# Rows of the slab products' sources moved 32 bytes into their 2304 bytes, weights left in place

**Trace summary.** How to read it: one execution, slowest core, us unless ns; L and a number is a source line. 1 busy time by engine, 2 the same in 40 slices (tenths; PEclk the granted TensorE clock), 3 DMA queues, 4 the chain that set the end, 5 groups by cost and what they waited for, 6 DMA issues and landing times.

```text
span 2922.0 us, 50391 instructions
## 1 busy us (share of the span) xinstructions
PE 2844.6 (97%) x19731; PEld 2511.7 (86%) x19731; DVE 1841.6 (63%) x2709; ACT 1125.6 (39%) x1937; POOL 488.5 (17%) x518
## 2 busy tenths in 40 slices
PE   8999899999999999999999999999999999999998
PEld 8997799999999889989987777888887777788886
DVE  7874777766655666857576665444578776654444
ACT  4245634322245665322243333222333564432223
POOL 4411214200012443400010001000034221100001
PEclk9999999999999999999999999999999999999999
DMA  4231022232232112322333322333333200133332
GB/s 137 91 94 51 23 65 88 87 94 91 90 103 85 55 50 66 95 93 92 94 108 104 101 85 87 94 100 95 95 99 94 69 6 2 51 95 94 101 94 86
DMA packets 71088, 241.20 MB, mean 83 GB/s; under 512 B 8336, under 2 KB 13456, under 8 KB 70928
## 3 DMA queue, kind: packets, MB, share of 16 engines
q1 hardware_dynamic: 69648, 234.75, 25.9%
q0 software_dynamic: 1280, 4.20, 0.5%
HBM read 231.51 MB, written 2.10 MB: 80 GB/s over the span
## 4 chain that ended last, share of the span: by engine, by line
PE 77%; DVE 13%; issue 5%; ACT 3%; POOL 2%; DVEq 1%; DMA 0%; SPq 0%; ACTq 0%; POOLq 0%
PE ps L280 44%; PE ps L309 21%; DVE conv_acc L356 4%; DVE conv_in L343 1%; DVE conv_acc L353 1%; DVE w_low L239 1%; PE ps L1491 1%; PE ps L1485 1%; POOL sb_run L1816 1%; PE ps L1934 1%; PE ps L1967 1%; PE ps L1512 1%; ACT x_hi L370 1%; PE ps L2347 1%; ACT w_high L234 1%
## 5 line engine op out<-in xcount | busy, mean ns | idle before, releaser
L280 PE MATMUL ps<-x_hi,w_high 128*128 128x264 f32 (+2 forms) x2712 | 698.2, 316 | 17.3 <-DVE x_lo L375 13.2
L280 PE MATMUL ps<-x_hi,w_low 128*128 128x264 f32 (+2 forms) x2712 | 693.1, 314 | 0.0
L280 PE MATMUL ps<-x_lo,w_high 128*128 128x264 f32 (+2 forms) x2712 | 692.6, 314 | 0.0
L234 ACT ACTIVATE w_high<-w_raw 128x1024 fp32r<-128x1024 f32 x426 | 446.6, 1050 | 406.1 <-DMA w_raw<-in_slabs 405.9
L239 DVE TENSOR_TENSOR w_low<-w_raw,w_high 128x1024 fp32r<-128x1024 f32 x346 | 434.5, 1256 | 183.6 <-ACT w_high L234 183.2
L280 PEld LDWEIGHTS ps<-x_hi,w_high 128*128 128x128 f32 x2712 | 445.2, 189 | 54.2 <-issue 11.5
L280 PEld LDWEIGHTS ps<-x_lo,w_high 128*128 128x128 f32 x2712 | 445.0, 189 | 30.8 <-issue 1.0
L280 PEld LDWEIGHTS ps<-x_hi,w_low 128*128 128x128 f32 x2712 | 445.1, 189 | 30.5
L356 DVE SCALAR_TENSOR_TENSOR conv_acc<-conv_in,par,conv_acc 128x528 f32<-128x528 f32 (+1 forms) x320 | 362.8, 1134 | 46.7 <-DVE conv_acc L353 3.7
L459 POOL TENSOR_TENSOR sqa<-sqa,rvar 128x512 f32<-128x512 f32 (+2 forms) x31 | 42.4, 1367 | 1342.8 <-ACT rvar L451 1341.5
L391 DVE TENSOR_TENSOR h<-ps,h 128x512 f32<-128x512 f32 (+1 forms) x120 | 83.3, 694 | 282.8 <-PE ps L280 192.7
(11 more groups left out here) (471 smaller groups left out, 4431.9 us busy)
## 6 DMA issues: line engine op xcount, KB each, us to landing
w_raw<-in_slabs SPq DMA_DIRECT2D x426, 512.0 KB, 3.6
rel_bias<-in_rel POOLq DMA_DIRECT2D x16, 256.0 KB, 2.8
h<-in_x SPq DMA_DIRECT2D x4, 528.0 KB, 7.5
out_y<-h SPq DMA_DIRECT2D x8, 256.0 KB, 2.1
sb_q_swap<-mix_x SPq DMA_DIRECT2D x16, 100.0 KB, 2.2
rel_k_swap<-mix_x SPq DMA_DIRECT2D x16, 96.0 KB, 2.9
mix_b<-mix_x SPq DMA_DIRECT2D x16, 64.0 KB, 2.3
rel_q_swap<-mix_x SPq DMA_DIRECT2D x16, 64.0 KB, 2.4
```

Of the source, the lines that this page charges most:

```text
L234: act.activation(w_high[:, n % RING, :], w_raw[:, n % RING, :], ACT.Copy).then_inc(S("w_hi"), 1)
L280: mm = pe.matmul(ps[:, 2 * tslot + k, 0:n], w, a[:, kb, c:c + n], start=first, stop=fin)
```

**Starting point.**

| what | value |
|---|---|
| time, median of three | 2923.1 us |
| time of the profiled execution | 2923.74 us |
| its span | 2922.0 us |
| mean granted TensorE clock | 0.994 |
| PE busy | 2844.6 us (97%) |
| DVE, ACT, POOL busy | 1841.6, 1125.6, 488.5 us |
| chain of waits, share of PE, of DVE | 77%, 13% |
| chain of waits, share of PE L280, of PE L309 | 44%, 21% |
| matmuls on PE in all | 19,731 |
| of these 512 columns wide in the slab products | 3 x (776 + 576 + 240 + 192) = 5,352 |

**Task.**

```python
h = h + _ssd_mixer(_rmsnorm(h, g), w_in, ...)          # u @ w_in, ..., hg @ w_out
kv = _rmsnorm(h, kv_norm) @ w_kv
q = _rmsnorm(h, sb_norm) @ w_q
h = h + o @ w_o
h = h + (silu(g) * val) @ w_down                       # g, val = causal conv of u @ w_up
...
x = x + chunked_rel_attention(rmsnorm(x, g), w_qkv, rel_bias, w_o)
x = x + gated_deltanet(rmsnorm(x, g), w_in, ..., w_o)
x = x + square(relu(h @ w_up)) @ w_down                # squared_relu_mlp, in both layers
return rmsnorm(x, final_norm)
```

**Modification.** The slice that `padded` hands out begins at element 8 of each row (32 bytes) and not at element 0. The tiles themselves stay where they were, so that nothing else in SBUF moves: the w_high and w_low slabs stay at multiples of 512 bytes, and hg_lo and the inputs of the convolutions stay as well. Rows used to begin at multiples of 2304 bytes from their tile; all reads and writes of these views, by any engine, now lie 32 bytes further on. The number and the shapes of the instructions are the same.

```diff
         def padded(name, n, dt=F32, at=None):
 
             t, at = place(name, [P, n, ROW], dt, at)
-            return t[:, :, 0:LA], at
+            return t[:, :, 8:8 + LA], at
```

**Forecast.** The prediction took TensorE to bound the kernel and added 16 us for the 512-column matmuls and nothing for the pairs: 2923 + 16 = 2939 us, 8 times in 10 between 2920 and 2965.

**Effect.** New time over old: 1.0115, so slower.

| | before | after |
|---|---|---|
| time, median | 2923.27 us (2922.76 to 2925.23) | 2957.48 us (2954.55 to 2959.77) |
| ratio, 95% interval | | 1.0115 [1.0099, 1.0131] |
| span of the profiled execution | 2922.0 us | 2954.4 us |
| PE busy | 2844.6 us | 2879.9 us |
| DVE, ACT busy | 1841.6, 1125.6 us | 1841.9, 1128.0 us |

The change costs 34.2 us, by the ratio 1.15%. The instructions are the same 50,391. VectorE, ScalarE and the clock have hardly moved (0.3 us, 2.4 us and nothing); TensorE is busy 35.3 us longer.

What follows compares the result with a forecast made beforehand.

Steps and rivals of the forecast that it cites:

- TensorE sets the time and only its reading can move it: Whole kernel: TensorE is busy throughout the 512-column stretch; only its reading of the moving rows can move the end.
- a row which no longer begins on 256 bytes pays 2 to 4 ns, 3 by estimate: 512-column matmuls: all begin on 256 bytes now and lose it, 3 ns each, 16 us.
- two records: Within one stage, hg_lo (rows 2112 bytes apart) reads 2 ns slower per matmul than hg_hi (rows 2304 apart).
- The 5,352 matmuls at 3 ns: All matmuls of 512 columns, each losing its 256-byte start: 16 us slower.
- the pairs lose nothing: Paired matmuls of 264 and 258 columns: put at nothing.
- one odd half before and after: Paired matmuls: one half at an odd place both before and after the change, so no cost.
- the sum: Whole kernel: 2923 + 16 = 2939 us, 0.5% slower.
- a collision with the weight loads: TensorE's matmuls: faster would need such a collision at present; chance of faster by over 0.2%: 0.12.
- The even 226.4 ns: L280's 512-column stretch of 300 us: 1325 matmuls, one every 226.4 ns, showing no present collision.

**Where the prediction was right and where it failed.**

**The main cause.** What was lost is TensorE's rate in the slab products, because the source rows no longer lie in the partition as they did against the weights. With sources 32 bytes off the weights' places a 512-column matmul follows the last after 233.3 ns in place of 226.7 (1536 of them in 358.40 us in place of 348.19). Moving the weights by the same 32 bytes as the sources brought all of it back (348.21 us for the 1536, 2924.9 us in all, ratio 1.0000 [0.9990, 1.0009]). Moving the weights alone, with the sources at their old places, brought the whole loss (358.40 us, 2956.4 us in all). So within these shifts of 32 bytes neither buffer's own place counts; their distance does.

Both are read by TensorE: in the 300 us from 1800 us of the changed kernel weight loads were under way for 240.3 us and matmuls for 299.7, so they overlap. That it is these two reads which meet is my inference, and no run shows it directly. VectorE and ScalarE, which write the weight buffers, don't fit as the cause: from 2010 to 2080 us of the changed kernel the starts of matmuls lie 233.4 ns apart on average where ScalarE writes w_high meanwhile (74 of them) and 233.3 ns where it doesn't (227), and with and without a write of w_low it is 233.2 and 233.4 ns (77 and 224 of them). Where the reads would meet, and by what mechanism the distance counts, no run shows; that it counts, they do (226.7 and 233.3 ns).

**That TensorE sets the time and only its reading can move it: right,** but the prediction looked at the moving rows alone. DVE busy went from 1841.6 to 1841.9 us, ACT from 1125.6 to 1128.0, PE from 2844.6 to 2879.9.

**That a row which no longer begins on 256 bytes pays 2 to 4 ns, 3 by estimate: the step that failed,** in size and in reason. The charge is 6.65 ns, more than twice that. And it isn't the row's own place: rows at 32 bytes were free with the weights at 32 (226.7 ns), and rows on multiples of 256 paid in full with the weights moved (233.3 ns). The estimate leaned on two records: hg_lo, whose rows are 2112 bytes apart, took 285 ns on average, hg_hi 283. Both means were the same after hg_hi alone had been moved, so a start of 32 bytes did not show in them. What they did hold was a sign of the real cause. Rows 2112 bytes apart begin at multiples of 64 bytes within 256, so hg_lo lay unevenly against the weights. With sources and weights both moved by 32 bytes hg_lo, which had stayed in its place, fell to 282 ns (284 or 285 in every kernel with the weights unmoved), while hg_hi, moved along with the weights, kept its 283. The 5,352 matmuls at 3 ns gave 16 us; at 6.65 ns they give 35.6 us.

**That the pairs lose nothing: wrong, though small, and against the prediction's own rule.** The reason given was one odd half before and after. But the halves of a 264 pair began at 0 and 1056 bytes and now begin at 32 and 1088, those of a 258 pair at 0 and 1032 and now at 32 and 1064. So two halves lie off 256 bytes where one did, and 3 ns for each of the 4,200 pairs counted here would have been 12.6 us more, some 29 us in all. Measured, pairs of 264 went from 240.0 to 241.7 ns, pairs of 258 from 238.9 to 240.0. Over 3 x (1232 + 480 + 384) / 2 = 3144 pairs of the one and 3 x 704 / 2 = 1056 of the other, that is 5.2 and 1.2 us.

**The whole sum is then 42 us, and 34 were measured,** 32.4 between the two profiled executions. Three parts of the kernel, found by laying the two chains side by side, hold the difference. In the first, 600 matmuls from 2139 us of the kernel before, the chain ran mostly through VectorE's convolution and not from matmul to matmul. The shares of the chain between 2136 and 2305 us were, before and after:

```profile
by line: DVE conv_acc L356 39.9%; PE ps L280 17.8%; issue 11.8%; DVE conv_acc L353 10.0%; DVE conv_in L343 9.5%; PE ps L2278 5.1%; DVEq L356 2.2%; PE ps L2269 1.0%; DVEq L353 0.8%; DVEq L661 0.5%; DVEq L352 0.5%; PE ps L466 0.5%; DVEq L257 
...
2139.21 5.47 PE ps L280 x24
...
2278.28 2.58 PE ps L2278 x6
```

```profile
by line: PE ps L280 98.2%; PE ps L2278 1.5%; PE ps L466 0.5%
...
2161.21 139.98 PE ps L280 x600
2301.19 2.57 PE ps L2278 x6
```

From the first of the 600 to the matmuls of line 2278 it took 2278.28 - 2139.21 = 139.1 us before and 140.0 after, 0.9 us more and not 600 x 6.65 ns = 4.0: the slower TensorE used up time in which it had been waiting for VectorE.

The other two parts lie between these pieces of the chain, before:

```profile
1426.19 68.81 PE ps L280 x576
...
2515.68 49.22 PE ps L280 x216
```

and after:

```profile
1435.50 69.11 PE ps L280 x576
...
2536.62 50.63 PE ps L280 x216
```

From 1426.19 us to the long stretch at 1790.17 us (1435.50 to 1801.96 after) lie 937 slab matmuls of 512 columns and 288 pairs of 258. They should have added 6.2 + 0.3 us, and 2.5 came (363.98 to 366.46 us). From 2278.28 to 2515.68 us lie 169 slab matmuls among other work. They should have added 1.1 us, and the part became 2.0 us shorter (237.40 to 235.43 us). The three parts together fall short by some 10 us, which is the whole gap between 42 and 32.4. Why the last two fall short no run was made to show.

**That the time would lie between 2920 and 2965 us: right, but not through the sum,** which gave 2939 us with 3 ns a matmul. The measured 2957 us is in the range because 5,352 matmuls at 6.65 ns make 35.6 us, and none of the rows read before the result shows a charge of that size. A result inside a range is no proof of a cause either: it took the runs that moved the other operand, with the sources (2924.9 us) and without them (2956.4 us).

**That a collision with the weight loads could only be one already there, whose end would make the kernel faster: a gap in the reasoning.** The even 226.4 ns (226.7 by the chain) was read as "no collision". None of these kernels took less than 226.7 ns for 512 columns in an unbroken stretch, so a collision, if that is what it is, was what the change could bring in. The change left the weights in place, so it altered the distance as much as the rows' own place, and the distance should have been a rival of its own.

**What stays open** is the law behind the distance. Measured for 512 columns: 226.7 ns at 0, 233.3 at 32 bytes, 228.9 at 64, 232.4 at 128, up, down and up again. The source rows of odd number already lie 256 bytes off the weights' multiples of 512 and cost nothing: from 1791 to 2130 us of the kernel before, the starts lie 226.7 ns apart for the odd rows and for the even ones. Why 504 columns take 226.7 ns at 0 and at 32 bytes is open too. For pairs there is a further unknown: their second halves lay 1056 or 1032 bytes into the row, and so 32 or 8 bytes off, already before the change. Other distances were not tried.

**What to carry to other kernels.**

In these kernels, where TensorE streams rows back to back and loads new weights for each, the places of the two operands in a partition counted together: 32 bytes of either one alone took 512 columns from 226.7 to 233.3 ns. Both on multiples of 256 bytes, or both 32 bytes beyond, gave the fastest rate (226.7 ns), and distances of 32, 64 and 128 bytes cost 0.65 to 1.6% of the kernel. A change of the layout that shifts one of them, be it by a small constant tile allocated between them, should be followed by a look at the time from one matmul to the next. Read that time from long unbroken stretches of the chain (length by count), which for 512 columns repeated here to 0.02 us, and not from the mean length of one record.

**What the runs showed of the hardware that was not expected.**

- The rate of the slab products' matmuls, each with newly loaded weights, changed with the distance of source and weights in the partition: for 512 columns 226.7, 233.3, 228.9 and 232.4 ns at 0, 32, 64 and 128 bytes.
- 504 columns take the same 226.7 ns as 512 at distance 0, and at 32 bytes too, where 512 take 233.3: leaving out 8 columns was worth 0 or 6.65 ns.
- The distance of 128 bytes, the largest of those tried, gave the slowest kernel, 2969.7 us.
- Pairs of matmuls on one weight can settle in more than one rhythm on the same source tiles: near 605 us 92.80 us for 768 in the changed kernel and 92.16 with the later products cut to 504 columns, which leaves these as they were; with sources at 128 bytes 240.0 ns in one stretch of 768 matmuls and 246.7 in one of 576, and with the weights alone moved 241.7 (92.80 / 384) and 240.0 (69.12 / 288). What chooses between them no run shows.
